# Token sums of two large down parts built by DRAM transfers during gate and up

### What does this kernel compute?

```
def conv_ffn(h, prev, w_gate, w_up, cw, cb, w_down):
    g = h @ w_gate
    ext = jnp.concatenate([prev, g], axis=1)
    a = jax.nn.silu(causal_dwconv(ext, cw, cb)) * (h @ w_up)
    return a @ w_down, ext[:, ext.shape[1] - (FFN_CONV_W - 1):]
```

### What does the change do?

While gate and up run, each step from 1 to 18 also stores the negatives of its two gated tiles: ACT copies `AT[:, 0:2]` with scale -1 into the buffer of the two convolution tiles, and SP stores that to a second DRAM buffer, `NEGATED`. When the last step of a large part has been stored (step 10 for part 0, step 18 for part 1), POOL issues 64 transfers from DRAM to DRAM for that part, in six rounds, waiting for each round to land: copies of blocks and quarters into a DRAM buffer `SUMMED`, then transfers that add a block or quarter of `NEGATED`, `GATED` or `SUMMED` to it. So all outer and inner token sums of a part come to lie in DRAM. POOL's subtractions of the large parts and DVE's T3 go.

SP later waits for the part's 64 transfers and then only loads: for each of the five split operands its quarters and inner sums (four to eight transfers of 1.95 MB together; the fourth quarter, T3, is loaded in place of the operand's own), and the two plain operands T2 and T3 (1.1 MB each). For part 0 the loads stand between the weight loads of the first down part and behind the first slabs; for part 1 in the last group of part 0 and at the start of part 1, each where PE's last use of the buffer allows. PE waits for these loads in place of POOL's count. Some buffers of token sums change place.

```
+        NEGATED = nc.dram_tensor("negated_spill", (P, FT * TOK), F32, kind="Internal").ap()
+        SUMMED = [nc.dram_tensor(f"token_sums{p}", (P, 6 * BLOCK + 5 * 4 * TOK), F32, kind="Internal").ap() for p in range(2)]
...
             def spill_gated(i):
                 sp.wait_ge(s_ar, i * 2 + 2)
                 sp.dma_start(GATED[:, ds(i * (2 * TOK), 2 * TOK)], AT[:, 0:2, :].rearrange("p a t -> p (a t)")).then_inc(s_ast, 16)
+                if type(i) is not int or i:
+                    sp.wait_ge(s_neg, i * 1 + NEG0)
+                    sp.dma_start(NEGATED[:, ds(i * (2 * TOK), 2 * TOK)], flat(RC, 8740, 2 * TOK)).then_inc(s_nst, 16)
...
             load_down(0, n, gd, rows)
             sp.wait_ge(s_ast, X_DONE + 16 * (STEPS_GU - KEPT))
             sp.wait_ge(s_prod, PRODUCTS * gd)
-            for b in range(4):
-                sp.dma_start(HTL[:, tiles, cols], gated_tiles(WHOLE[0])[:, tiles, cols]).then_inc(s_jl[b], 16)
-            with sp.Fori(1, 4) as i:
-                load_down(i, n, gd, rows)
+            sp.wait_ge(s_at, 6 * KEPT)
+            sp.wait_ge(s_sum, SUM0 + 16 * SUM_LOADS)
+
+            def load_operand(part, r):
+                s, _, n = WLOAD[r]
+                dst = whole_operand(r, part)
+                src = block_sum(part, {4: 0, 6: 3}[r]) if r in (4, 6) else blocks_of(spilled(GATED, part))[{0: 0, 1: 2, 5: 3}[r]]
+                sp.dma_start(dst[:, 4:8, :], src[:, 4:8, :]).then_inc(s, 16)
+                sp.dma_start(dst[:, 0:4, 0:QUARTER], src[:, 0:4, 0:QUARTER]).then_inc(s, 16)
+                sp.dma_start(dst[:, 0:4, QUARTER:HALF], quarter_sums(part, r, 3)).then_inc(s, 16)
+                if r in (0, 1, 5):
+                    at = {0: 5712, 1: 7344, 5: 0}[r]
+                    sp.dma_start(flat(RC, at, 12, QUARTER), quarter_sums(part, r, 0, 3)).then_inc(s, 16)
+                    return
...
+            load_operand(0, 0)
+            load_down(1, n, gd, rows)
+            load_operand(0, 1)
+            load_down(2, n, gd, rows)
+            load_second(0)
+            load_third(0)
+            load_down(3, n, gd, rows)
+            load_operand(0, 6)
...
+            sp.wait_ge(s_prod, PRODUCTS * (GU_END + 8))
+            load_operand(0, 5)
+            load_operand(0, 4)
             with sp.Fori(1, 4) as i:
-                whole_slabs(i, 0, ())
+                whole_slabs(i, 0)
+            sp.wait_ge(s_sum, SUM0 + 16 * 2 * SUM_LOADS)
             sp.wait_ge(s_jp, 14 * 3 + 2)
-            whole_block(0)
+            load_operand(1, 0)
             sp.wait_ge(s_jp, 14 * 3 + 4)
-            whole_block(2)
-            whole_slabs(0, 1, (1, 3))
+            load_operand(1, 1)
+            whole_slabs(0, 1, begin=True)
...
+            def negated(i, base):
+                act.wait_ge(s_ar, i * 2 + 2 * base + 2)
+                act.activation(flat(RC, 8740, 2 * TOK), AT[:, 0:2, :].rearrange("p a t -> p (a t)"), ACT.Copy, scale=-1.0).then_inc(s_neg, 1)
+
             def five(i, tail=True):
                 first_copied(i, 0, 0, at_body(i, -1, 9))
                 if tail:
+                    act.wait_ge(s_nst, i * 16 + (NST0 - 32))
                     first_taps(i, -1)
                 first_copied(i, 0, 1, at_body(i, 0, 1))
                 if tail:
                     silus(i, -1)
+                    negated(i, -1)
...
                 dve.wait_ge(s_ast, i * 16 + X_DONE)
+                dve.wait_ge(s_neg, i * 1 + (NEG0 - 1))
...
-                    dve.tensor_tensor(left, right, left, ALU.subtract).then_inc(s_jt, 1)
...
+            def copy(dst, src):
+                pool.dma_start(dst, src).then_inc(s_sum, 16)
+                issued[0] += 1
+
+            def add(dst, src):
+                pool.dma_start(dst, src, accum_op=ALU.add, max_dma_last_dim=4352).then_inc(s_sum, 16)
+                issued[0] += 1
...
+            for part in range(2):
+                last_step = (WHOLE[part] + 15) // 2
+                pool.wait_ge(s_ast, X_DONE + 16 * (last_step + 1))
+                pool.wait_ge(s_nst, NST0 + 16 * last_step)
+                b11, b12, b21, b22 = blocks_of(spilled(GATED, part))
+                n11, n12, n21, n22 = blocks_of(spilled(NEGATED, part))
+                t1, t2, t3, t4, less1, less4 = [block_sum(part, n) for n in range(6)]
+                direct = ((0, b11, n11), (1, b21, n21), (5, b22, n22))
+                later = ((4, t1, less1), (6, t4, less4))
+                for dst, src in ((t1, b12), (less1, n12), (t3, b22), (t2, b22), (t4, b21), (less4, n21)):
+                    copy(dst, src)
+                for r, b, less in direct:
+                    quarters_copied(part, r, b)
+                landed()
+                for dst, src in ((t1, n11), (less1, b11), (t3, n12), (t4, n22), (less4, b22)):
+                    add(dst, src)
+                for r, b, less in direct:
+                    quarters_less(part, r, less)
+                landed()
+                for dst, src in ((t2, less1), (t4, t1), (less4, less1)):
+                    add(dst, src)
+                for r, b, less in direct:
+                    quarters_ended(part, r, b)
+                landed()
+                for r, b, less in later:
+                    quarters_copied(part, r, b)
+                landed()
+                for r, b, less in later:
+                    quarters_less(part, r, less)
+                landed()
+                for r, b, less in later:
+                    quarters_ended(part, r, b)
+                landed()
```

More of the change, by code:

```diff
@@ L740, in hybrid_step @@
         s_jr, JR0 = s_mov, QB
-        YR = [flat(RB, 2048 * s, D) for s in range(4)] + [flat(RF, 0, D)]
+        YR = [flat(RB, 2048 * s, D) for s in range(4)] + [flat(RF, 2448, D)]
         SQF = [RS[:, :], VTF[:, 1904:1904 + TOK]]
@@ L878, in whole_token_sum, with blocks_of, quarters_of, spilled @@
         def whole_token_sum(r, t):
[L879 to L882, removed]
+            pieces = WFOUR_TOK[t] if r == 4 else (WTOK[r][t],)
+            return [p[:, n, :] for p in pieces for n in range(p.shape[1])]
+        def blocks_of(t):
+            return [t[:, 8 * j:8 * j + 8, h * HALF:(h + 1) * HALF] for j in range(2) for h in range(2)]
+        def quarters_of(b):
+            return [b[:, 4 * h:4 * h + 4, c * QUARTER:(c + 1) * QUARTER] for h in range(2) for c in range(2)]
+        def spilled(t, part):
+            return t[:, WHOLE[part] * TOK:(WHOLE[part] + 16) * TOK].rearrange("p (a t) -> p a t", t=TOK)
+        def block_sum(part, n):
+            return SUMMED[part][:, n * BLOCK:(n + 1) * BLOCK].rearrange("p (a t) -> p a t", t=HALF)
+        def quarter_sums(part, r, t, n=1):
+            at = 6 * BLOCK + (4 * WORDER.index(r) + t) * TOK
+            return SUMMED[part][:, at:at + n * TOK].rearrange("p (a t) -> p a t", t=QUARTER)
         def steps(eng, n, body, peel=False):
@@ L1140, in whole_slab, with whole_slabs @@
                              rows[:, j, :, ds(i * 512 + k * 256, 256)]).then_inc(s_jf[k][j], 16)
[L1142 to L1147, removed]
+            def whole_slabs(i, part, begin=False):
                 last = 4 * part - 1
@@ L2166, in _, with loaded @@
             pe.wait_ge(s_quad, PRODUCTS * GU_END)
+            def loaded(r, part):
+                s, before, n = WLOAD[r]
+                pe.wait_ge(s, before + 16 * n * (part + 1))
             def whole_product(i, base, r, part, before):
@@ L4435, in whole_deep @@
[L4435 to L4449, removed]
@@ L4519, in _, with landed, quarters_copied @@
-            whole_deep(5, 63)
-            whole_third(5)
-            whole_four(1, 67)
+            issued = [0]
+            def copy(dst, src):
[4 more added lines that the diff above has]
+                issued[0] += 1
+            def landed():
+                pool.wait_ge(s_sum, SUM0 + 16 * issued[0])
+            def quarters_copied(part, r, b):
+                _, b12, b21, b22 = quarters_of(b)
+                for t, src in ((0, b12), (3, b22), (1, b22), (2, b21)):
+                    copy(quarter_sums(part, r, t), src)
@@ new lines, in quarters_less, with quarters_ended @@
+            def quarters_less(part, r, less):
+                n11, n12, _, n22 = quarters_of(less)
+                for t, src in ((0, n11), (3, n12), (1, n12), (2, n22)):
+                    add(quarter_sums(part, r, t), src)
+            def quarters_ended(part, r, b):
+                add(quarter_sums(part, r, 1), quarters_of(b)[0])
+                add(quarter_sums(part, r, 2), quarter_sums(part, r, 0))
+            for part in range(2):
[31 more added lines that the diff above has]
+                landed()
```

141 lines of the change are left out of this document (40 added, 101 removed).

### What does the profiler show before the change?

The page is one execution under the profiler, slowest core; times in us unless marked ns, Lnnn a source line. Parts: engine busy times, 40 slices in busy tenths (PEclk is TensorE's granted clock), DMA queues, the critical chain, the costliest instruction groups (busy, mean ns, idle before and its releaser), DMA issues.

```text
span 3037.1 us, 48795 instructions
## 1 busy us (share of the span) xinstructions
PE 2931.9 (97%) x18050; PEld 2534.1 (83%) x18050; DVE 2250.8 (74%) x4250; ACT 429.4 (14%) x1063; POOL 259.7 (9%) x250
## 2 busy tenths in 40 slices
PE   8999999999989999999999999999999998989998
PEld 7788888788546895777999999999999978988986
DVE  6899753543657766348888888888888778888776
ACT  3100021111542002120010110101100000000013
POOL 0000100100021000004000000000000034052021
PEclk9999999999999999999999999999999999999999
DMA  7222234340238215634223232232222342242222
GB/s 237 78 84 84 63 94 142 109 134 11 80 120 288 97 56 171 226 100 147 99 90 116 89 107 98 90 125 90 98 98 91 109 163 96 84 141 70 97 74 96
DMA packets 309427, 337.26 MB, mean 111 GB/s; under 512 B 12664, under 2 KB 288764, under 8 KB 306863
## 3 DMA queue, kind: packets, MB, share of 16 engines
q1 hardware_dynamic: 303530, 309.43, 31.1%
q0 software_dynamic: 5760, 26.03, 2.6%
HBM read 306.41 MB, written 38.18 MB: 113 GB/s over the span
## 4 chain that ended last, share of the span: by engine, by line
PE 89%; DVE 6%; issue 2%; ACT 1%; DMA 1%; SPq 0%; DVEq 0%; ACTq 0%
PE ps L2105 21%; PE ps L1458 14%; PE ps L2111 11%; PE ps L2186 7%; PE ps L1239 7%; PE ps L1571 6%; PE ps L1206 3%; PE ps L1812 3%; PE ps L2192 3%; PE ps L1819 2%; PE ps L1374 2%; PE ps L2025 2%; PE ps L1214 2%; PE ps L1870 2%; PE ps L1614 1%
## 5 line engine op out<-in xcount | busy, mean ns | idle before, releaser
L1458 PE MATMUL ps<-xT_region_b,weight_ring 128*128 128x272 f32 x992 | 235.0, 393 | 0.3 <-issue 0.3
L2105 PE MATMUL ps<-xT_region_b,weight_ring 128*128 128x136 f32 x1848 | 234.6, 279 | 0.0
L2105 PEld LDWEIGHTS ps<-xT_region_b,weight_ring 128*128 128x128 f32 x1848 | 223.6, 190 | 0.3
L1458 PEld LDWEIGHTS ps<-xT_region_b,weight_ring 128*128 128x128 f32 x992 | 188.2, 190 | 39.6 <-issue 0.9
L2111 PE MATMUL ps<-region_f 128*128 128x272 f32 x720 | 172.5, 393 | 2.0 <-DVE region_f L4053 2.0
L2111 PEld LDWEIGHTS ps<-region_f 128*128 128x128 f32 x720 | 135.0, 190 | 28.5 <-DVE region_f L4053 2.2
L2111 PE MATMUL ps<-xT_region_b,weight_ring 128*128 128x272 f32 x672 | 157.9, 392 | 0.0
L2111 PEld LDWEIGHTS ps<-xT_region_b,weight_ring 128*128 128x128 f32 x672 | 127.7, 190 | 26.3
L2671 ACT ACTIVATE region_c<-ps 128x136 f32<-128x136 f32 x102 | 29.0, 284 | 789.0 <-PE ps L2105 720.0
L2105 PE MATMUL ps<-xT_region_b 128*128 128x136 f32 x1008 | 127.1, 279 | 0.9 <-DVE xT_region_b L3847 0.9
L2105 PEld LDWEIGHTS ps<-xT_region_b 128*128 128x128 f32 x1008 | 121.4, 190 | 1.1 <-DVE xT_region_b L3847 1.1
(11 more groups left out here) (733 smaller groups left out, 6569.6 us busy)
## 6 DMA issues: line engine op xcount, KB each, us to landing
weight_ring<-in_w_ffn_gate SPq DMA_DIRECT2D x44, 1024.0 KB, 5.1
weight_ring<-in_w_ffn_up SPq DMA_DIRECT2D x44, 1024.0 KB, 6.5
weight_ring<-in_w_in SPq DMA_DIRECT2D x36, 1024.0 KB, 7.0
weight_ring<-in_w_ffn_down SPq DMA_DIRECT2D x32, 1024.0 KB, 5.2
weight_ring<-in_w_out SPq DMA_DIRECT2D x16, 1024.0 KB, 13.3
weight_ring<-in_w_ffn_down SPq DMA_DIRECT2D x32, 384.0 KB, 3.3
gated_spill<-region_c SPq DMA_DIRECT2D x19, 544.0 KB, 3.1
residual_spill<-xT_region_b SPq DMA_DIRECT2D x2, 4352.0 KB, 18.2
```

What stands on the lines that cost most here:

```text
L1458: mm = pe.matmul(q_bank(q, r), lhs[:, t * P:(t + 1) * P], rhs[:, t, :], start=(t == 0), stop=(t == 7))
L2105: mm = pe.matmul(deep_prod(r, m), lhs[:, t, :], rhs[:, t, :], start=(t == 0), stop=(t == 3))
```

### How long did it take before?

| | |
|---|---|
| median of 3 runs | 3036.93 us (3036.05 to 3037.86) |
| the profiled execution's own time | 3038.83 us |
| its span in the profile | 3037.1 us |
| PE busy | 2931.9 us (97%) |
| DVE busy | 2250.8 us (74%) |
| ACT busy | 429.4 us (14%) |
| POOL busy | 259.7 us (9%) |
| hardware queue (SP) | 309.43 MB, 31.1% of 16 engines' span |
| software queue (POOL) | 26.03 MB, 2.6% |

### What was expected?

The prediction took PE, busy 97% of the span, as the bound. Profiled 3038.8 - 30 (gain) + 80 (two parts' sums delaying weight slabs) = 3088.8; the median, 1.9 lower, 3087 us; range 3004 to 3170.

### What happened to the run time?

New time over old: 1.0101, so slower.

The changed kernel takes 3067.64 us in the median of 4 runs (3065.77 to 3069.67), the kernel before, on the same chip, 3037.22 (3036.05 to 3037.86). The ratio is 1.0101, 95% interval 1.0083 to 1.0118: 30.4 us slower. The forecast was slower, 3087 us.

A forecast was written before the change was run, and what follows sets the result against it.

The forecast's parts named there:

- The gain: Eight groups of the large down parts: without POOL's sums and DVE's one 128x2176 subtraction, 30 us go.
- The ceiling: Eight groups of the large down parts: at most 33.0 us to gain, 409.8 against 8 x 47.1.
- Added work on ACT, SP and DVE: Gate/up steps: negation of 1.3 us, second store and new waits cost nothing, up to 2 us once.
- Engine time of a part: Sums of one part on the DMA engines: copies 37 us, adds 78, together 115 (89 to 141).
- Packets: POOL's queue beside weight slabs: packets near 4 KB, 163 ns each, take turns with slab packets of 48 ns.
- The second pair and its slack: Last slabs of a gate/up pass: 27.4 us instead of 6.3, slack 4.1, so PE stalls some 17 us.
- The first pair: Earlier weight slabs of a gate/up pass: given no price; only the last pair had one.
- Part 0's sum: Gate/up passes from near 1925: 2.4 passes of 17 us, 41 us, taken as 40.
- Part 1 taken alike: Three kept steps and first down part: part 1's sums cost the same 40 us as part 0's.
- Rival 1: Sums come thinly, so slabs are not delayed: faster, 3007 us, or 3021 with small packets; chance 0.30.
- Rival 2: Packets of 2 KB delay the pair by 10.6 us, 15 us a part: no change, 3031 to 3043; chance 0.08.
- Rival 3: Sums come too late, SP waits with down weights queued behind: +276 us, 3313 or less; chance 0.04.

The follow-up runs named there:

- e1: Changed kernel with all 128 transfers that build token sums left out, all other added work kept: 3001.55 us, ratio 0.9883 to the kernel before.
- e7: Changed kernel with the adding transfers split at 1088 bytes instead of 4352: 3077.01 us, ratio 1.0132 to the kernel before.
- e2: Changed kernel with the adding transfers left out and the copies kept: 3035.47 us, ratio 0.9995 to the kernel before.
- e8: Changed kernel with both parts' transfers paced in earlier windows than in e6, 25 us a pass for part 0: 3004.77 us, ratio 0.9891 to the kernel before.
- e6: Changed kernel with both parts' transfers started in paced windows and SP's wait for part 1 cut in two: 3024.88 us, ratio 0.9956 to the kernel before.
- e9: e8 with part 0's portions started at the eleventh product of a pass instead of the first: 3034.52 us, ratio 0.9994 to the kernel before.

### Why was the prediction right, and where its terms were off?

**The gain: right.** 30 taken, 31.2 in the trace of the changed kernel, with the mechanism read from the earlier trace rows. It stays a reading of traces, though a close one: no run puts POOL's sums back and leaves all else. The ceiling of 33.0 was too low for the change as a whole: without the transfers the kernel gains 35.2, 32.8 of it in the groups and 2.6 in the first down part, where POOL's sums ran as well before. No experiment separates the reason for those 2.6.

**Added work on ACT, SP and DVE: right.** The negation takes 1.11 us (1.3 taken), the slab behind it goes out about 1 us later, and e1 shows all of it hidden.

**Engine time of a part: too small.** The copies were right (37 us taken, 36.8 measured); the adds were taken at 78 of a range 52 to 104, and took 116, that is 2.2 times a copy by the byte, over rows short and long. A part costs 153 us instead of 115, over the upper end of 141. The Trainium skill (Collectives: The Full Stack, section "The bandwidth ceiling: the fold count and why AG ≠ RS ≠ AR") puts ReduceScatter at half the rate of AllGather because its add needs two reads on one ring. The 141 us a part that the prediction got by it was nearer than the value taken; that the second read is the reason, no run here shows.

**Packets: right for copies, wrong for most adds.** In the first pass with sums POOL's queue moves packets of 3.8 KB, in the second start of the adds of 1.07 KB, one row each. DMA queues of the changed kernel from 1948 to 1968 and from 1976 to 1990:

```profile
q0 software_dynamic: 1476, 5.67, 82.8%
...
q0 software_dynamic: 1470, 1.58, 77.1%
```

A copy's packet holds its engine for 0.828 x 20 x 16 / 1476 = 0.18 us (0.163 taken), an adding one for 0.12.

**The second pair and its slack: right.** 27.4 us forecast beside full 4 KB packets, 27.2 measured; slack 4.1 against 4.9; a stall of 17 against 15.0.

**The first pair: taken at nothing, wrong.** Only the last pair of a pass had a price in the prediction. The third stall, 13.4 us, is the first pair's, whose `up` slab took 31.5 us beside a full queue.

**Part 0's sum: right by two errors that cancel.** 2.4 passes of 17 us made 41. In fact four passes are longer, by 17.2, 8.1, 16.2 and 1.1 us: 42.6. More engine time filled more passes, and smaller packets made one of them cheaper. In the third, three sums have whole blocks as source and destination, whose rows are longer, and the software packets average 2.07 MB / 700 = 3 KB. That lengthens the first pair's way (25.4 us with the short packets of e7), but it is not the whole reason for the dear pass, since in e7 it is no cheaper.

**Part 1 taken alike: wrong.** This is the step that makes the forecast 20 us too high. Part 1 cost 15.0 in the kept steps and 4.1 in the first down part, 19.1 instead of 40. Its sums, too, are in the queue for over 200 us, from 2343 to 2565, but only two passes with 1 MB slabs fall in that stretch, and they pay 7.8 and 7.5 us (55.8 and 55.4, where 48.0 and 47.9 were taken before), not 17. In the first of them it is the first pair again: DVE stands idle until its `up` slab (issued 2356.08) has landed, and PE goes on 8.4 us after that, behind work of DVE. DVE, PE and that slab's issue:

```profile
2373.52 0.69 DVE L3909 TENSOR_TENSOR xT_region_b<-weight_ring 128x512 f32<-128x512 f32 x1 [6.20 <-issue]
2381.93 4.00 PE L2158 MATMUL ps<-xT_region_b,weight_ring 128*128 128x136 f32 x16 [5.71 <-DVE ext L4171]
...
weight_ring<-in_w_ffn_up SPq DMA_DIRECT2D x1, 1024.0 KB, 17.4
```

In e2 that slab lands after 26.0 us, and PE, again 8.4 us behind, has stalled for 14.4. What a pass pays hangs on how much of the queue its slabs meet. In the first down part the slabs are of 0.39 MB, and beside sums queued almost throughout it takes 87.0 us, 6.7 over e1. The prediction asked which loads share the ring, not how much slack each has.

**Rivals.** Rival 1 (sums come thinly, 3007) describes e8, not the changed kernel: POOL issues a copy of 1024 rows in about 0.9 us, half of what was estimated, and the queue fills. Rival 2's packets of 2 KB did not show: 3.8 KB in the copies, 1.07 and 3 KB in the adds looked at. Rival 3 (sums late) did not come near: part 1's last sums are issued near 2565 and landed by 2576; SP loads the first of them at 2726. In the sharing the turn-taking by packet from the earlier trace rows held: 1475 packets against 1480 in e7. The Trainium skill (DMA: Bandwidth & Descriptors, section "Queues, rings and completion order") says that an engine goes round its queues a packet at a time; these counts, and 1466 against 1468 in e6, agree.

**What stays open.** Why an adding transfer makes a packet of each row where a copy fills 4 KB; and why the adds of e9 leave turns unused (in one pass 1040 software packets beside 2080 of the pair), where those of the changed kernel fill theirs.

### What carries over to other kernels?

Work moved to idle DMA engines is not free if its queue is full when a late load comes: look for the load with the least slack, here 4.9 us behind a pair that lands in 7.3, and keep the bulk transfers out of the time between its issue and its landing. Loads with more slack come next when the queue stays full: the first pair, with some 13 us, cost a stall of 13.4. A few waits on the matmul count did that here, and turned 30 us lost into 33 us won (e8), with the same transfers. And each stage has its own slack: a price read in one loop must not be carried to the next.

### What did the runs show of the hardware?

Adding transfers between DRAM buffers moved 17.3 MB in 116 us of 16 engines, 149 GB/s; copies 12.3 MB in 36.8, 334 GB/s. While both queues had work, SP's issue itself slowed: three of the four slabs of the third slow pass took 6.8 to 8.6 us each to issue, where the same took 0.37 to 0.53 before. SP's queue, changed kernel:

```profile
2055.26 6.81 SPq L1091 DMA_DIRECT2D weight_ring<-in_w_ffn_up  x1
2067.23 8.59 SPq L1091 DMA_DIRECT2D weight_ring<-in_w_ffn_gate  x1
2075.92 7.30 SPq L1091 DMA_DIRECT2D weight_ring<-in_w_ffn_up  x1
```
